# Hybrid streaming encoder on eight cores: both residual additions on VectorE, a row behind their scaling, in place of GpSimd

## The chip, the cores and the metric

The kernel runs as one program on the 8 cores of one Trainium2 chip, each core on its own share of the work and without exchange between them. The metric is the device time of the slowest core in microseconds (us). Engines are named as in the profile: PE is TensorE, DVE is VectorE, ACT is ScalarE, POOL is GpSimd, SP is SyncE; a name with q behind it is that engine's queue.

## The reference

One layer of an encoder in two sub-layers, each with a norm before and behind:

```
h = rmsnorm(x, g_pre1)
z = h @ w_in                    # columns: S5 input 512, pooling input 256, memory queries 256
gates = sigmoid(h @ w_gate + b_gate)          # three branches
merged = gates0 * (y_ssm @ w_br_ssm) + gates1 * (y_pool @ w_br_pool) + gates2 * (y_mem @ w_br_mem)
x = x + rmsnorm(merged @ w_out, g_post1)      # first residual
h2 = rmsnorm(x, g_pre2)
a, g = split(h2 @ w_ffn_up); f = (gelu(conv3(a) + b_dw) * g) @ w_ffn_down
x = x + rmsnorm(f, g_post2)                   # second residual
```

`y_ssm` is a linear recurrence over time with complex states (32 groups of 64), `y_pool` a trailing mean over 2 to 16 frames, `y_mem` attention into 256 memory tokens. The model width is 1024, the inner width of the feed-forward part 2816, and there are 2 sequences of 8192 frames and 16 short ones of 16. The change concerns the two lines that add to `x`.

## The kernel before

Each core takes a quarter of one long sequence (and two short ones) and works with features on the 128 partitions and time along the free dimension, so a tensor of width 1024 is eight rows `ot` of 128 x time. A prologue (up to about 315 us) makes the tables of the recurrence and the state at the core's first frame from all frames before it. The rest is four tiles `j` = 0 to 3 of 520, 520, 528 and 520 frames (`mains`). The order on every engine is written out by hand, with semaphores between the engines; there is no scheduler.

For tile j each engine runs `back(t)` and `ffn(t)`. `back` holds gates and branches (VectorE's `product`, line L1740, multiplies gate and branch; `halves` is a view), the merging additions on GpSimd (L1995, L2003), the output projection `out` with its norm and the first residual, then `front` of the next tile (input projection, transposes L703, attention, inputs of the scan), and the norm before the feed-forward part. `ffn` holds the up projection (VectorE's convolution L1827 and L1830), the down projection `dn`, and on GpSimd the scan of the next tile: 65 dependent steps of small additions (`scan_step`, L1900), a cast at the end (`states_out`, L1974, semaphore `s_sbf`). ScalarE may empty the first product of the down projection (L1295) only after that cast, because the scan's states lie in the same memory. The second residual of tile j is done inside `back` of tile j+1, or at the very end for the last tile.

A residual is two instructions for each row `ot`. `resid_scale` on VectorE (L1732) multiplies the projection's output `m2T` by the gain and the norm's factor `rstd` into `tf`, a ring of three rows, and counts `s_rd`. `add_resid` on GpSimd (L1985) waits for that count, adds the row of `tf` to `x` and counts `s_x2`. Who waits for `s_x2`: VectorE before it writes a row of `tf` again (`tf_place`, three rows on), ScalarE before it squares the new x for the next norm (L1011), VectorE before it makes `h2`, and SyncE before it stores y. SyncE's queue has behind that store a weight load and the load of x for tile j+2 into the same buffer (L2116).

GpSimd's `back` before, in order: second residual of the last tile, merging additions, first residual, then `pooling` of the next tile (it waits for VectorE's `front`), then the scan.

## Time and profile before

| | |
|---|---|
| median of 3 runs | 1636.33 us (1632.67 to 1709.35) |
| the profiled execution, its own time | 1635.53 us |
| its span on the slowest core (core 1) | 1634.0 us |
| spans of the other cores | 1622.3 to 1631.2 us |
| mean granted TensorE clock | 0.856 of full speed on core 1 |
| TensorE matmuls busy | 78% of the span |
| VectorE, ScalarE, GpSimd busy | 40%, 39%, 39% |

The span is from the first to the last instruction of the core. All rows below are of core 1. In a row of the timeline the first number is the start, the second the time from the first start to the last end of a group of like instructions, and in brackets stands how long the engine was idle before and what ended it.

### The profile page before, as it was taken

Reading aid. Unit: us, or ns where it says so; the run is one execution under the profiler, and the core shown is the slowest. Engines: PE = TensorE matmul, PEld = TensorE weight load, DVE = VectorE, ACT = ScalarE, POOL = GpSimd, SP = SyncE. Lnnn points to the kernel's source line nnn. Section 1 sums busy time; section 2 is a strip of 40 time slices with the busy share of each in tenths; the row PEclk is TensorE's granted clock in tenths of the full one; section 3 lists DMA queues with packets and bytes.
Section 4 is the critical chain, followed back from the end, with each engine's and each line's share of the span. In section 5 each row is a group of like instructions: output and inputs, shape, how many; then the busy total and the mean of one; then the engine's idle time right before and its main releaser. Section 6 shows DMA issues by size and latency. Waiting matters only on the chain.

```text
span 1634.0 us, 30863 instructions; the slowest of 8 cores (1622.3 to 1634.0 us)
## 1 busy us (share of the span) xinstructions
PE 1271.5 (78%) x10368; PEld 980.5 (60%) x10368; DVE 657.9 (40%) x1181; ACT 629.5 (39%) x1341; POOL 641.0 (39%) x1402
## 2 busy tenths in 40 slices
PE   4899654782089879879996895999868889968993
PEld 1466423562057657767884774878636777856783
DVE  6777835431012555303355450223454402334522
ACT  4445212330024535323445441334546623344531
POOL 1886000166602367612443775113367722440003
PEclk9999877786559779987995997979779997988997
DMA  8767879299998213332630332543203332522331
GB/s 167 106 103 111 116 107 217 84 114 129 124 170 174 78 52 130 130 110 85 222 130 1 113 131 72 177 145 122 98 27 130 106 129 102 179 82 79 130 125 73
DMA packets 33211, 191.27 MB, mean 117 GB/s; under 512 B 9056, under 2 KB 9952, under 8 KB 18656
## 3 DMA queue, kind: packets, MB, share of 16 engines
q1 hardware_dynamic: 26000, 144.73, 26.2%
q0 software_dynamic: 7056, 44.57, 21.0%
q8 instruction: 86, 1.41, 0.3%
q14 instruction: 69, 0.57, 0.1%
HBM read 224.61 MB, written 40.70 MB: 162 GB/s over the span
## 4 chain that ended last, share of the span: by engine, by line
PE 39%; POOL 25%; issue 14%; DVE 11%; DMA 5%; ACT 3%; POOLq 1%; DVEq 0%; SPq 0%; ACTq 0%
PE ps L532 27%; POOL s_ct L1900 11%; POOL s_arena L1900 10%; DMA s_wB<-wbf 3%; DVE s_wB L1369 2%; PE ps L828 2%; DMA s_wA<-wbf 2%; PE ps L826 1%; PE ps L575 1%; DVE s_arena L1732 1%; POOLq L1897 1%; PE ps L703 1%; PE ps L546 1%; PE ps L566 1%; POOL wbf L2030 1%
## 5 line engine op out<-in xcount | busy, mean ns | idle before, releaser
L532 PE MATMUL ps<-s_arena,s_wA 128*128 128x260 bf16 (+1 forms) x6784 | 836.9, 282 | 111.0 <-DVE s_arena L1819 44.1
L532 PEld LDWEIGHTS ps<-s_arena,s_wA 128*128 128x128 bf16 x6784 | 664.9, 99 | 261.0 <-issue 145.2
L1985 POOL TENSOR_TENSOR s_arena<-s_arena 128x520 f32<-128x520 f32 (+1 forms) x64 | 97.7, 1548 | 397.5 <-DVE s_arena L1732 397.5
L1900 POOL TENSOR_TENSOR s_ct<-s_arena,s_A 128x32 f32<-128x32 f32 x522 | 173.4, 332 | 72.8 <-POOL s_arena L1900 0.4
L1732 DVE SCALAR_TENSOR_TENSOR s_arena<-s_arena,s_prm,s_rstd 128x520 f32<-128x520 f32 (+1 forms) x64 | 85.8, 1387 | 270.3 <-ACT s_rstd L1034 270.3
L1900 POOL TENSOR_TENSOR s_arena<-s_arena,s_ct 128x32 f32<-128x32 f32 x522 | 154.2, 295 | 74.8
L1740 DVE SCALAR_TENSOR_TENSOR s_arena<-s_arena,ps 128x520 f32<-128x520 f32 (+1 forms) x96 | 66.9, 697 | 227.7 <-ACT s_arena L1148 136.1
L1827 DVE SCALAR_TENSOR_TENSOR s_arena<-s_arena,s_prm 128x520 f32<-128x520 f32 (+1 forms) x88 | 67.6, 768 | 182.5 <-ACT s_ahist L1286 182.5
L1148 ACT ACTIVATE s_arena<-ps,s_hbias 128x520 f32<-128x520 f32 (+1 forms) x96 | 66.5, 696 | 180.5 <-PE ps L532 180.4
L1269 ACT COPY s_arena<-s_ahist 128x2 f32<-128x2 f32 x132 | 21.0, 190 | 204.4 <-PE ps L532 202.8
L546 PE MATMUL ps<-s_sq,s_onesb 128*128 128x260 bf16 (+1 forms) x256 | 53.6, 308 | 58.3 <-ACT s_sq L1011 57.7
L1011 ACT ACTIVATE s_sq<-s_arena 128x520 bf16<-128x520 f32 (+1 forms) x128 | 78.5, 633 | 33.9 <-POOL s_arena L1985 9.9
L1281 ACT ACTIVATE s_arena<-ps,s_prm 128x520 f32<-128x520 f32 (+1 forms) x132 | 81.2, 658 | 0.0
L1295 ACT COPY s_arena<-ps 128x520 f32<-128x520 f32 (+1 forms) x32 | 18.9, 591 | 160.9 <-PE ps L532 89.6
L826 PE MATMUL ps<-s_Tm,s_arena 128*65 128x128 bf16 (+1 forms) x128 | 38.6, 301 | 53.8 <-POOL s_arena L1974 53.8
L2003 POOL TENSOR_TENSOR s_arena<-s_arena 128x520 bf16<-128x520 f32 (+1 forms) x32 | 41.2, 1288 | 91.9 <-DVE s_arena L1740 91.9
L1830 DVE SCALAR_TENSOR_TENSOR s_arena<-s_arena,s_prm 128x520 f32<-128x520 f32 (+1 forms) x88 | 67.2, 763 | 9.9 <-DVE s_arena L1827 0.9
L546 PEld LDWEIGHTS ps<-s_sq,s_onesb 128*128 128x128 bf16 x256 | 22.3, 99 | 75.6 <-issue 73.1
L566 PE MATMUL ps<-s_arena,s_wA 128*128 128x512 bf16 x192 | 48.7, 403 | 24.4 <-ACT s_arena L1308 24.2
L1175 ACT ACTIVATE s_arena<-ps 65x1024 bf16<-65x1024 f32 (+1 forms) x16 | 16.3, 1020 | 121.3 <-PE ps L828 121.3
L1819 DVE TENSOR_TENSOR s_arena<-ps,s_arena 128x520 bf16<-128x520 f32 (+1 forms) x88 | 61.1, 694 | 1.2 <-ACT s_arena L1247 0.8
L828 PE MATMUL ps<-s_Pm,s_arena 64*65 64x128 bf16 (+1 forms) x256 | 60.7, 334 | 0.0
(206 smaller groups left out, 1591.0 us busy)
## 6 DMA issues: line engine op xcount, KB each, us to landing
s_wA<-wbf SPq DMA_DIRECT2D x85, 1024.0 KB, 5.8
wbf<-wsrc POOLq DMA_DIRECT2D x22, 1024.0 KB, 20.1
s_wA<-wbf SPq DMA_DIRECT2D x32, 704.0 KB, 4.1
s_wA<-xpre POOLq DMA_DIRECT2D x12, 1024.0 KB, 11.6
s_wB<-wbf SPq DMA_DIRECT2D x20, 512.0 KB, 6.9
s_arena<-xT SPq DMA_DIRECT2D x3, 2080.0 KB, 20.2
yT<-s_arena SPq DMA_DIRECT2D x3, 2080.0 KB, 7.4
wbf<-wsrc POOLq DMA_DIRECT2D x8, 704.0 KB, 77.7
```

The costliest lines, as they stand in the source:

```text
L532: ins = pe.matmul(ap[:, hf, 0:hn], lh, rh[:, hf * hn:(hf + 1) * hn], start=kc == 0, stop=kc == kcn - 1)
L546: ins = pe.matmul(ap[:, hf, 0:hn], onesb[:], src[:, hf * hn:(hf + 1) * hn], start=kc == 0, stop=kc == 7)
L828: ins = pe.matmul(o, Sbf[r0:r0 + 64, 0:ncn, g2 * 2 + ri], Pm[r0:r0 + 64, ri, g2, :], start=False, stop=ri == 1)
L1011: ac.activation(out=sq[:, u % 3, 0:n], in_=src, func=AF.Square, scale=scale).then_inc(s_sq, 1)
L1148: ac.activation(out=halves(tA[:, ot % 4, :], t), in_=ap[:, :, 0:t["hn"]], func=AF.Tanh, scale=0.5, bias=hbias[:, br * 8 + ot:br * 8 + ot + ...
L1281: ac.activation(out=dst, in_=src, func=AF.Identity, scale=prm[:, P_WDW + jq * 3 + 2:P_WDW + jq * 3 + 3], bias=prm[:, P_BDW + jq:P_BDW + jq ...
L1732: v.scalar_tensor_tensor(out=dst[:, 0:n], in0=m2T[:, ot, 0:n], scalar=prm[:, gofs + ot:gofs + ot + 1], in1=rstd[:, i % 2, 0:n], op0=ALU.mu ...
L1740: v.scalar_tensor_tensor(out=halves(dst, t), in0=halves(tA[:, ot % 4, :], t), scalar=1.0, in1=ap[:, :, 0:hn], op0=ALU.add, op1=ALU.mult).t ...
L1827: m = mark(v.scalar_tensor_tensor(out=cb[:, HC:W], in0=ab[:, HC - 1:W - 1], scalar=wd[1], in1=cb[:, HC:W], op0=ALU.mult, op1=ALU.add))
L1830: v.scalar_tensor_tensor(out=cb[:, HC:W], in0=ab[:, HC - 2:W - 2], scalar=wd[0], in1=cb[:, HC:W], op0=ALU.mult, op1=ALU.add).then_inc(s_c2, 1)
L1900: step(po_.tensor_tensor(out=out, in0=a, in1=b, op=op))
L1985: po_.tensor_tensor(out=x[:, ot, 0:n], in0=x[:, ot, 0:n], in1=tf[:, u % 3, 0:n], op=ALU.add).then_inc(s_x2, 1)
```

## The change

Both additions move from GpSimd to VectorE. A new `resid_add` does for one row what a turn of `add_resid` did, with the same wait on `s_rd` and the same count of `s_x2`. At the output projection and at the end it stands one row behind `resid_scale`; inside `back` of the next tile it takes the place of VectorE's bare wait on `s_rd` in front of each product. `add_resid` and its three calls are gone from GpSimd's program. Shapes, types, buffers and semaphores stay.

```diff
--- before.py
+++ after.py
@@ -1732,6 +1732,13 @@
             v.scalar_tensor_tensor(out=dst[:, 0:n], in0=m2T[:, ot, 0:n], scalar=prm[:, gofs + ot:gofs + ot + 1],
                                    in1=rstd[:, i % 2, 0:n], op0=ALU.mult, op1=ALU.mult).then_inc(s_rd, 1)
 
+        def resid_add(t, which, ot):
+            n = t["n"]
+            x = xb_of(t)
+            u = tf_at[(which, t["j"], ot)]
+            v.wait_ge(s_rd, rd_count(which, t["j"]) - 7 + ot)
+            v.tensor_tensor(out=x[:, ot, 0:n], in0=x[:, ot, 0:n], in1=tf[:, u % 3, 0:n], op=ALU.add).then_inc(s_x2, 1)
+
         def product(t, br, ot):
             j, hn = t["j"], t["hn"]
             freed(v, ("g", j, br, ot))
@@ -1750,7 +1757,7 @@
                 if j:
                     if ot < 7:
                         resid_scale(mains[j - 1], "dn", ot + 1)
-                    v.wait_ge(s_rd, rd_count("dn", j - 1) - 7 + ot)
+                    resid_add(mains[j - 1], "dn", ot)
                 product(t, 1, ot)
 
             def chunk_columns():
@@ -1800,6 +1807,9 @@
                 make_h(hT, xb_of(nt), nt["n"], 0, "in", j + 1)
             for ot in range(8):
                 resid_scale(t, "out", ot)
+                if ot:
+                    resid_add(t, "out", ot - 1)
+            resid_add(t, "out", 7)
             if j + 1 < NM:
                 front(mains[j + 1])
             full_wait(v, ("out", j, 7))
@@ -1879,6 +1889,9 @@
             ffn(t)
         for ot in range(8):
             resid_scale(mains[-1], "dn", ot)
+            if ot:
+                resid_add(mains[-1], "dn", ot - 1)
+        resid_add(mains[-1], "dn", 7)
 
     pwr = [sm[:, 14 + i, :] for i in range(9)]
     pwi = [sm[:, 23 + i, :] for i in range(9)]
@@ -1976,18 +1989,8 @@
                     step(ins)
             ins.then_inc(s_sbf, 1)
 
-        def add_resid(t, which):
-            n = t["n"]
-            x = xb_of(t)
-            for ot in range(8):
-                u = tf_at[(which, t["j"], ot)]
-                po_.wait_ge(s_rd, rd_count(which, t["j"]) - 7 + ot)
-                po_.tensor_tensor(out=x[:, ot, 0:n], in0=x[:, ot, 0:n], in1=tf[:, u % 3, 0:n], op=ALU.add).then_inc(s_x2, 1)
-
         def back(t):
             j, n = t["j"], t["n"]
-            if j:
-                add_resid(mains[j - 1], "dn")
             for ot in range(8 if j else 0):
                 u = tf_at[("b2", j, ot)]
                 freed(po_, ("b", j, 1, ot))
@@ -2001,7 +2004,6 @@
                 po_.wait_ge(s_ma, 8 * j + ot + 1)
                 freed(po_, ("b", j, 0, ot))
                 po_.tensor_tensor(out=mgT[:, ot, 0:n], in0=m2T[:, ot, 0:n], in1=tf[:, u % 3, 0:n], op=ALU.add).then_inc(s_mg, 1)
-            add_resid(t, "out")
             if j + 1 < NM:
                 pooling(mains[j + 1])
 
@@ -2067,7 +2069,6 @@
         for t in mains:
             back(t)
             ffn(t)
-        add_resid(mains[-1], "dn")
 
     def scan_count(j):
         return sum(len(t["segs"]) for t in mains[:j + 1])
```

VectorE at the output projection of tile 0, from making `hT` of the next tile (L1610) to `front` (L1672), before and now:

```order
 L1610 SCALAR_TENSOR_TENSOR s_arena<-s_arena,s_prm,s_rstd 128x520 x8
-L1732 SCALAR_TENSOR_TENSOR s_arena<-s_arena,s_prm,s_rstd 128x520 x8
+L1732 SCALAR_TENSOR_TENSOR s_arena<-s_arena,s_prm,s_rstd 128x520 x2
+L1740 TENSOR_TENSOR s_arena<-s_arena 128x520
+L1732 SCALAR_TENSOR_TENSOR s_arena<-s_arena,s_prm,s_rstd 128x520
+L1740 TENSOR_TENSOR s_arena<-s_arena 128x520
```

The pair of the last two lines repeats to the end of the eight rows, with two additions last, and L1672 follows. The addition is L1740 in the new numbering, the product L1747. Eight instructions have become sixteen.

VectorE inside `back` of tile 1, where the last rows of tile 0's second residual stand among the products, before:

```order
L1732 SCALAR_TENSOR_TENSOR s_arena<-s_arena,s_prm,s_rstd 128x520
L1740 SCALAR_TENSOR_TENSOR s_arena<-s_arena,ps 128x520
L1732 SCALAR_TENSOR_TENSOR s_arena<-s_arena,s_prm,s_rstd 128x520
L1740 SCALAR_TENSOR_TENSOR s_arena<-s_arena,ps 128x520 x2
L1760 TENSOR_SCALAR s_arena<-ps 128x4x65x2 x2
```

And now:

```order
L1732 SCALAR_TENSOR_TENSOR s_arena<-s_arena,s_prm,s_rstd 128x520
L1740 TENSOR_TENSOR s_arena<-s_arena 128x520
L1747 SCALAR_TENSOR_TENSOR s_arena<-s_arena,ps 128x520
L1732 SCALAR_TENSOR_TENSOR s_arena<-s_arena,s_prm,s_rstd 128x520
L1740 TENSOR_TENSOR s_arena<-s_arena 128x520
L1747 SCALAR_TENSOR_TENSOR s_arena<-s_arena,ps 128x520
L1740 TENSOR_TENSOR s_arena<-s_arena 128x520
L1747 SCALAR_TENSOR_TENSOR s_arena<-s_arena,ps 128x520
L1767 TENSOR_SCALAR s_arena<-ps 128x4x65x2 x2
```

Each product has an addition in front of it, and the last addition stands behind the seventh product.

GpSimd from the end of tile 1's scan to the start of tile 2's, before:

```order
L1974 CAST s_arena<-s_arena 128x2080
L1985 TENSOR_TENSOR s_arena<-s_arena 128x520 x8
L1995 TENSOR_TENSOR s_arena<-s_arena 128x520 x8
L2003 TENSOR_TENSOR s_arena<-s_arena 128x520 x8
L1985 TENSOR_TENSOR s_arena<-s_arena 128x520 x8
L1930 COPY s_arena<-s_phist 128x2x15 x3
L1935 TENSOR_TENSOR s_arena<-s_arena 128x2x570
```

And now:

```order
L1987 CAST s_arena<-s_arena 128x2080
L1998 TENSOR_TENSOR s_arena<-s_arena 128x520 x8
L2006 TENSOR_TENSOR s_arena<-s_arena 128x520 x8
L1943 COPY s_arena<-s_phist 128x2x15 x3
L1948 TENSOR_TENSOR s_arena<-s_arena 128x2x570
```

Both groups of eight additions of L1985 are gone from GpSimd; the rest of its order is as it was.

## Rows read from the trace of the kernel before

**Rows 1.** The page: busy time of each engine, and the chain that ended last

```profile
PE 1271.5 (78%) x10368; PEld 980.5 (60%) x10368; DVE 657.9 (40%) x1181; ACT 629.5 (39%) x1341; POOL 641.0 (39%) x1402
PE 39%; POOL 25%; issue 14%; DVE 11%; DMA 5%; ACT 3%; POOLq 1%; DVEq 0%; SPq 0%; ACTq 0%
```

**Rows 2.** Lines L1732, L1985 and L1777 alone, duration min/median/max

```profile
L1732 DVE SCALAR_TENSOR_TENSOR s_arena<-s_arena,s_prm,s_rstd x64: 752/1770/1877, 535.8 to 1621.4; 128x520 f32<-128x520 f32 x48, 128x528 f32<-128x528 f32 x16
...
L1985 POOL TENSOR_TENSOR s_arena<-s_arena x64: 1272/1684/1764, 536.7 to 1624.3; 128x520 f32<-128x520 f32 x48, 128x528 f32<-128x528 f32 x16
...
L1777 DVE TENSOR_TENSOR s_arena<-s_arena x8: 691/694/748, 362.9 to 398.6; 128x520 f32<-128x520 f32 x8
```

**Rows 3.** Timeline round tile 0's output projection: start, us, what, idle before

```profile
535.83 11.64 DVE L1732 SCALAR_TENSOR_TENSOR s_arena<-s_arena,s_prm,s_rstd 128x520 f32<-128x520 f32 x8 [12.49 <-ACT s_rstd L1034]
547.39 1.29 DVE L1672 TENSOR_SCALAR s_arena<-ps 128x520 f32<-128x520 f32 x2
...
536.73 13.12 POOL L1985 TENSOR_TENSOR s_arena<-s_arena 128x520 f32<-128x520 f32 x8 [19.34 <-DVE s_arena L1732]
...
577.34 0.33 POOL L1953 COPY s_arena<-s_Sst 128x32 f32<-128x32 f32 x1 [0.31 <-POOL s_phist L1941]
...
548.22 4.09 PE L703 MATMUL ps<-s_identb,s_arena 128*65 128x128 bf16 x32 [1.69 <-DVE s_arena L1672]
```

**Rows 4.** End of tile 1's scan, and all waits of ScalarE on it

```profile
701.27 1.92 POOL L1974 CAST s_arena<-s_arena 128x2080 bf16<-128x2080 f32 x1 [0.19 <-POOL s_Sst L1961]
...
ACT s_arena L1295 <- POOL s_arena L1974: 71.3, 3, 30.7
```

**Rows 5.** Timeline of tile 3's output projection

```profile
1457.73 11.60 DVE L1732 SCALAR_TENSOR_TENSOR s_arena<-s_arena,s_prm,s_rstd 128x520 f32<-128x520 f32 x8 [19.42 <-ACT s_rstd L1034]
...
1458.63 13.07 POOL L1985 TENSOR_TENSOR s_arena<-s_arena 128x520 f32<-128x520 f32 x8 [18.91 <-DVE s_arena L1732]
...
1460.44 0.64 ACT L1011 ACTIVATE s_sq<-s_arena 128x520 bf16<-128x520 f32 x1 [2.96 <-POOL s_arena L1985]
```

**Rows 6.** Timeline of the last additions and the store behind them

```profile
1611.59 11.59 DVE L1732 SCALAR_TENSOR_TENSOR s_arena<-s_arena,s_prm,s_rstd 128x520 f32<-128x520 f32 x8 [41.81 <-ACT s_rstd L1034]
...
1612.49 13.06 POOL L1985 TENSOR_TENSOR s_arena<-s_arena 128x520 f32<-128x520 f32 x8 [140.79 <-DVE s_arena L1732]
...
1625.64 0.34 SPq L2121 DMA_DIRECT2D yT<-s_arena  x1
```

**Rows 7.** Timeline of tile 0's second residual, inside tile 1

```profile
737.71 1.43 DVE L1732 SCALAR_TENSOR_TENSOR s_arena<-s_arena,s_prm,s_rstd 128x520 f32<-128x520 f32 x2 [58.74 <-ACT s_rstd L1034]
744.62 1.45 DVE L1732 SCALAR_TENSOR_TENSOR s_arena<-s_arena,s_prm,s_rstd 128x520 f32<-128x520 f32 x1
769.02 0.70 DVE L1740 SCALAR_TENSOR_TENSOR s_arena<-s_arena,ps 128x520 f32<-128x520 f32 x1 [20.97 <-ACT s_arena L1148]
769.64 0.75 DVE L1732 SCALAR_TENSOR_TENSOR s_arena<-s_arena,s_prm,s_rstd 128x520 f32<-128x520 f32 x1
773.67 0.70 DVE L1740 SCALAR_TENSOR_TENSOR s_arena<-s_arena,ps 128x520 f32<-128x520 f32 x1 [0.87 <-ACT s_arena L1148]
...
772.95 1.28 POOL L1985 TENSOR_TENSOR s_arena<-s_arena 128x520 f32<-128x520 f32 x1 [1.12 <-DVE s_arena L1732]
```

**Rows 8.** Timeline of VectorE: prices of back-to-back instructions

```profile
398.01 1.36 DVE L1777 TENSOR_TENSOR s_arena<-s_arena 128x520 f32<-128x520 f32 x2
...
584.97 0.76 DVE L1827 SCALAR_TENSOR_TENSOR s_arena<-s_arena,s_prm 128x520 f32<-128x520 f32 x1 [2.68 <-ACT s_ahist L1286]
585.84 0.76 DVE L1830 SCALAR_TENSOR_TENSOR s_arena<-s_arena,s_prm 128x520 f32<-128x520 f32 x1
```

**Rows 9.** Loading of tile 2's input and its first reader

```profile
781.62 0.33 SPq L2116 DMA_DIRECT2D s_arena<-xT  x1
...
DMA to landing us min/median/max: 10.3/10.3/10.3
...
798.37 0.63 ACT L1011 ACTIVATE s_sq<-s_arena 128x528 bf16<-128x528 f32 x1
```

## The prediction

> **What bounds the kernel now.** I read the page first, then the chain that ended last, and then the timeline of each engine round the places that the change touches. The page has VectorE and GpSimd busy 40% and 39% of the span and TensorE 78% [rows 1], so neither engine is short of time on the whole. The chain says more: it runs through TensorE for 39% and through GpSimd for 25% [rows 1]. A busy share of 39% with a quarter of the chain means that GpSimd holds the others up in a few places. The reader is to see which.
>
> The one that costs most is the scan of the next tile. It starts at 577.34 [rows 3], ends with the cast at 701.27 [rows 4], and ScalarE, which may not empty the first product of the down projection before that, waits 71.3 us for it in the three tiles that have a next one [rows 4]. So from tile 0 to tile 2 whatever makes the scan start earlier makes all that follows earlier, one for one, and the scan starts when VectorE has come through its residual scalings and then `front`. The other two places are tile 3's output projection, where the squares of ScalarE follow the additions one by one [rows 5], and the end, where the store of y is issued at 1625.64, 0.1 us behind the last addition [rows 6].
>
> **The residual as it runs now.** A scaling (L1732) takes 0.752 us at its least and 1.770 in the median, an addition on GpSimd (L1985) 1.272 and 1.684 [rows 2]. The least of a scaling is what it takes with GpSimd idle: 0.75 at 769.64, and two in 1.43 at 737.71; beside an addition it takes 1.45 [rows 7]. So the two engines hold each other up, and eight pairs take 11.56 us of VectorE (535.83 to 547.39) and end on GpSimd 14.02 us after the first scaling began [rows 3]. The Trainium skill ("SBUF — State Buffer", "Who interferes with whom") says that a VectorE instruction with two SBUF inputs and a GpSimd instruction that reads SBUF exclude each other for the whole instruction. By that rule alone a pair would take 0.75 + 1.28 = 2.03 us and eight 16.2; the trace has 1.67 a pair (13.12 over 8), so the rule's direction agrees and its size doesn't. The sum below doesn't use it.
>
> **Price of the new form.** The added instruction is not new to this trace: L1777 is the same addition on VectorE, 128x520 f32 from two f32 operands in SBUF, at 0.694 us [rows 2]. What counts back to back is the step from one start to the next. Two scalings in 1.43 with 0.75 for the second give a step of 0.68 [rows 7]; two additions in 1.36 with 0.69 for the second give 0.67 [rows 8]. A pair is then **1.35 us**. From below the step behind an addition could be the 0.62 that stands between the product at 769.02 and the scaling at 769.64 [rows 7], a pair of 1.30. From above, an instruction that waits for the very one in front of it starts 0.87 after it (584.97 to 585.84) [rows 8]; with that wait exposed in both steps a pair is 1.74. The new code puts one other instruction between a scaling and its addition, so each wait should be over when it is reached, and I take 1.35, from the rows with the same operands and no wait on the instruction in front.
>
> **Output projection of tiles 0 to 2** (three times). VectorE now needs 8 x 1.35 = 10.8 us where it needed 11.56 before it comes to L1672: **0.76 us** each. Does it get through? TensorE's transposes (L703) wait for L1672, 1.69 us in tile 0 [rows 3], so the 0.76 fits inside that wait and moves them as a whole. Behind them everything as far as the scan follows in a chain. GpSimd loses eight additions here, but it then waited for `front` anyway: its own copy and add come later. Sum 3 x 0.76 = 2.3 us. With 1.30 a pair it is 3 x 1.16 = 3.5.
>
> **Output projection of tile 3.** No next tile stands between, and the last addition is what ScalarE's last square waits for. Now it ends 1458.63 + 13.07 - 1457.73 = 13.97 us after the first scaling [rows 5]. In the new order the last addition starts after eight scalings and seven additions, 8 x 0.68 + 7 x 0.67 = 10.13, and ends at 10.13 + 0.69 = 10.82. **3.1 us** off. ScalarE's square takes 0.64 [rows 5] against a pair of 1.35, so it isn't late next. With 1.30 a pair it is 3.5.
>
> **The last additions.** The same eight pairs at the end: 1612.49 + 13.06 - 1611.59 = 13.96 now [rows 6], 10.82 then: **3.1 us**, and the store follows the last addition as it does now. SyncE queues its three small stores behind that store, and they move with it.
>
> **Second residual of tiles 0 to 2**, inside the next tile. Here an addition goes in front of each product. Now a step is a scaling of 1.45 beside GpSimd and a product of 0.62, 2.07 us at most [rows 7]; then scaling, addition and product take 0.68 + 0.67 + 0.62 = 1.97. No difference, and four of the eight rows lie there. From the fifth on VectorE waits for ScalarE, 20.97 us at 769.02 [rows 7], and the additions fit into such gaps. The last addition is the one delayed: on GpSimd it ends at 772.95 + 1.28 = 774.23; on VectorE it stands behind the seventh product, which starts at 773.67, and ends near 773.67 + 0.62 + 0.69 = 774.98 [rows 7]. SyncE holds the store of y for it, and behind that a weight load and the load of tile 2's input, issued at 781.62, landed 10.3 us later at 791.9, first read at 798.37 [rows 9]. That is 6.4 us of cover for a delay of 0.8: **nothing**. Without the cover it would cost 0.8 us in each of two tiles.
>
> **Sum:** 2.3 + 3.1 + 3.1 = 8.5 us, off the profiled execution's 1635.5 (span 1634.0 and 1.5 round it): 1627.0. The median of the runs shown lies 0.8 above that execution, so **1627.8 us**, 0.5% faster. A measurement of this kernel can't well tell less than about 2% from no change.
>
> **Rivals.** (a) *No overlap between the instructions.* If each starts only when the one in front has ended, a pair costs 0.75 + 0.69 = 1.44 us, the three output projections gain 11.56 - 11.5 = nothing, and the two tails gain 13.96 - 11.5 = 2.4 each: 1636.3 - 4.9 = 1631.4. Against it speak the two scalings in 1.43. The Trainium skill ("VectorE: DVE Perf Modes", "The DRAIN you can't avoid") has this as a rule: the next VectorE operation doesn't start until the pipe is empty. The steps of 0.68 and 0.67 in this trace go against it as far as the reported ends do.
> (b) *The gain of tiles 0 to 2 is lost on the way to the scan*, since TensorE or ScalarE is late there next; the tails alone give 6.2: 1630.1. For it: VectorE idles several times in that stretch. Against it: TensorE's wait for L1672.
> (c) *Slower.* The waits of each addition for its scaling and of the fourth scaling on for the buffer that an addition must free (the buffers rotate by three) are all exposed, a pair costs 1.74. Then the output projections of tiles 0 to 2 get longer, 8 x 1.74 = 13.9 against 11.56, 2.4 us late to the scan in each of three, 7.1 us, and the tails are as long as now: 1643.4. It ends on the slower side from 1.57 us a pair, where 3 x (11.56 - 8p) + 2 x (13.96 - 8p) is zero. Before, GpSimd's additions ran beside the scalings; in one queue nothing runs beside them, and that is the one way in which this change can cost time.
> (d) *It doesn't do what it says*: a scaling's 1.7 us isn't due to GpSimd but to the buffers, and nothing moves: 1636. Against it: 0.75 at 769.64.
>
> **Chances.** Forecast 0.70; (a) 0.11; (b) 0.09; (c) 0.05; (d) 0.05. The range: below, 10.5 us off (1.30 a pair) gives 1625.8, and the two lower runs shown lie 3.7 us apart, so 1620; above, (a), (b) and (d) with as much spread, so 1638. (c) is left out. No case reaches 33 us, which is what 2% is: within 2% 0.97; I leave 0.01 for faster and 0.02 for slower by over that, for (c) together with a late load.
>
> **What would show it.** Right: sixteen instructions in 10.8 us at the output projections and at the end, scalings at 0.75 us everywhere, the addition at 0.69, scans that start 0.8, 1.5 and 2.3 us earlier than now, the last store some 8.5 us earlier, no wait of ScalarE for tile 2's input. Wrong: steps of 0.75 or 0.87 between VectorE's instructions (a, c), TensorE waiting for something else than L1672 at the transposes (b), or a scan that itself got longer or shorter, which nothing in the sum provides for.

## The result, and the profile after

The changed kernel takes 1622.55 us (median of 4 runs, lowest 1620.84), the kernel before 1635.76 on the same chip: a ratio of **0.9922, interval [0.9899, 0.9945]**, 12.8 us less by the ratio. Run again beside two variants it gave 1622.84 and 0.9918 [0.9904, 0.9933]. The forecast was 1627.8 with a range of 1620 to 1638; the gain was forecast at 8.5 us.

The profiled execution took 1623.26 us, its slowest core 1621.7 (1634.0 before). The median core is the better measure of what one edit is worth, since cores differ by some 10 us in when they come to tile 0's output projection: the median of the cores' spans went from 1629.25 to 1618.4, **10.8 us** less. In experiments 5 and 7 pairs of cores had a lower granted clock (0.84 to 0.85) than the others and set the time of most runs, so these two are read by their stages.

The page of the changed kernel, its busy times and its chain of waits, against [rows 1]:

```profile
PE 1270.5 (78%) x10368; PEld 980.5 (60%) x10368; DVE 655.2 (40%) x1245; ACT 630.4 (39%) x1341; POOL 543.6 (34%) x1338
...
PE 38%; POOL 25%; issue 15%; DMA 9%; DVE 7%; ACT 4%; POOLq 1%; DVEq 0%; SPq 0%; ACTq 0%
```

GpSimd is busy 97.4 us less. VectorE has 64 instructions more and is busy 2.7 us **less**. Its share of the chain falls from 11% to 7%, that of DMA rises from 5% to 9%, which experiment 9 comes back to. GpSimd keeps its 25%: that is the scan, which nothing here touched. The lines of the scaling (L1732) and of the new addition (L1740) alone, with durations min/median/max in ns, against [rows 2]:

```profile
L1732 DVE SCALAR_TENSOR_TENSOR s_arena<-s_arena,s_prm,s_rstd x64: 746/754/769, 532.8 to 1611.1; 128x520 f32<-128x520 f32 x48, 128x528 f32<-128x528 f32 x16
...
L1740 DVE TENSOR_TENSOR s_arena<-s_arena x64: 684/692/701, 534.2 to 1612.4; 128x520 f32<-128x520 f32 x48, 128x528 f32<-128x528 f32 x16
```

A scaling no longer takes 1.77 us but 0.754, all 64 of them. That is why VectorE's busy time fell: its scalings went from 85.8 to 47.6 us (38.2 less), the additions brought 43.9, and the other 8.4 of -38.2 + 43.9 - 8.4 = -2.7 are for the most part (some 7.6) time in which two instructions overlap, since each starts before the reported end of the one in front.

The timeline of tile 0's output projection on core 3, against [rows 3] (start, us, what, idle time before):

```profile
532.81 1.43 DVE L1732 SCALAR_TENSOR_TENSOR s_arena<-s_arena,s_prm,s_rstd 128x520 f32<-128x520 f32 x2 [12.49 <-ACT s_rstd L1034]
534.16 0.69 DVE L1740 TENSOR_TENSOR s_arena<-s_arena 128x520 f32<-128x520 f32 x1
534.77 0.76 DVE L1732 SCALAR_TENSOR_TENSOR s_arena<-s_arena,s_prm,s_rstd 128x520 f32<-128x520 f32 x1
535.44 0.69 DVE L1740 TENSOR_TENSOR s_arena<-s_arena 128x520 f32<-128x520 f32 x1
...
543.07 1.29 DVE L1672 TENSOR_SCALAR s_arena<-ps 128x520 f32<-128x520 f32 x2
543.90 4.04 PE L703 MATMUL ps<-s_identb,s_arena 128*65 128x128 bf16 x32 [0.39 <-DVE s_arena L1672]
...
572.97 0.69 POOL L1966 COPY s_arena<-s_Sst 128x32 f32<-128x32 f32 x1 [0.31 <-POOL s_phist L1954]
```

Read the steps from start to start. A scaling is followed after 0.67 us (534.77 to 535.44), an addition after **0.61** (534.16 to 534.77), so a pair is 1.28 and not 1.35. L1672 comes 10.26 us after the first scaling (11.56 in [rows 3]), 1.30 less, and TensorE's wait for it shrinks by the same 1.30, from 1.69 to 0.39. The scan's first copy comes 40.16 us after the first scaling where it came 41.51: 1.35 less. The whole gain is handed through.

Tile 3's output projection and the last additions with the store, same core, against [rows 5] and [rows 6]:

```profile
1452.45 1.43 DVE L1732 SCALAR_TENSOR_TENSOR s_arena<-s_arena,s_prm,s_rstd 128x520 f32<-128x520 f32 x2 [19.43 <-ACT s_rstd L1034]
...
1454.64 0.64 ACT L1011 ACTIVATE s_sq<-s_arena 128x520 bf16<-128x520 f32 x1 [2.44 <-DVE s_arena L1740]
1455.92 0.64 ACT L1011 ACTIVATE s_sq<-s_arena 128x520 bf16<-128x520 f32 x1 [0.64 <-DVE s_arena L1740]
...
1461.49 1.30 DVE L1740 TENSOR_TENSOR s_arena<-s_arena 128x520 f32<-128x520 f32 x2
...
1602.77 1.43 DVE L1732 SCALAR_TENSOR_TENSOR s_arena<-s_arena,s_prm,s_rstd 128x520 f32<-128x520 f32 x2 [41.81 <-ACT s_rstd L1034]
...
1613.20 0.34 SPq L2122 DMA_DIRECT2D yT<-s_arena  x1
```

ScalarE's squares now come every 1.28 us (1454.64 to 1455.92), still held by the additions and idle 0.64 before each: ScalarE isn't late next. The last addition ends 1461.49 + 1.30 - 1452.45 = 10.34 us after the first scaling (13.97 before), and the store is issued 10.43 us after it (14.05 before).

**Where the time went, by stages.** The execution is cut at the events that the prediction uses; each number is the median of the 8 cores' stage in one execution, in us. "out" is the first scaling of a tile's output projection, "second" the first scaling of its second residual.

```
stage                                    before   after   difference
start to out, tile 0                     530.76  531.00    +0.24
out to next scan, tile 0                  41.51   40.16    -1.35
out to next scan, tile 1                  45.65   44.18    -1.47
out to next scan, tile 2                  42.34   40.30    -2.04
out to second, tile 3                    153.86  150.22    -3.64
second to store of y, tile 3              14.06   10.43    -3.63
the three scans, start to cast           373.19  373.60    +0.41
cast to second, tiles 0, 1, 2            108.95  108.98    +0.03
second, tile 0, to out, tile 1           103.98  104.37    +0.39
second, tile 1, to out, tile 2           103.79  104.69    +0.90
second, tile 2, to out, tile 3           101.92  101.18    -0.74
```

The five stages that the change was expected to shorten give 12.1 us. All others together give back about 1.3 of them in the median core. Part of several rows is TensorE's clock and not the edit; the part on the prediction takes it out.

### The profile page after: what moved, and what is told of

Read it like the earlier page. It is cut to its first block, busy times and chain, and to the rows that moved or that the text cites. A ratio compares the mean times of both kernels' runs of the same rounds, so it can differ in the third digit from the quotient of the medians.

```text
span 1621.7 us, 30839 instructions; the slowest of 8 cores (1611.9 to 1621.7 us)
## 1 busy us (share of the span) xinstructions
PE 1270.5 (78%) x10368; PEld 980.5 (60%) x10368; DVE 655.2 (40%) x1245; ACT 630.4 (39%) x1341; POOL 543.6 (34%) x1338
## 4 chain that ended last, share of the span: by engine, by line
PE 38%; POOL 25%; issue 15%; DMA 9%; DVE 7%; ACT 4%; POOLq 1%; DVEq 0%; SPq 0%; ACTq 0%
PE ps L532 24%; POOL s_ct L1913 11%; POOL s_arena L1913 10%; DMA s_wB<-wbf 5%; PE ps L828 2%; DMA s_wA<-wbf 2%; PE ps L566 2%; PE ps L575 2%; PE ps L826 1%; DMA yT<-s_arena 1%; POOLq L1910 1%; DMA s_arena<-wsrc 1%; PE ps L546 1%; PE ps L703 1%; DVE s_wB L1369 1%
## 5 line engine op out<-in xcount | busy, mean ns | idle before, releaser
L1747 DVE SCALAR_TENSOR_TENSOR s_arena<-s_arena,ps 128x520 f32<-128x520 f32 (+1 forms) x96 | 66.9, 697 | 226.8 <-ACT s_arena L1148 109.0
L1732 DVE SCALAR_TENSOR_TENSOR s_arena<-s_arena,s_prm,s_rstd 128x520 f32<-128x520 f32 (+1 forms) x64 | 47.6, 755 | 270.3 <-ACT s_rstd L1034 270.3
L1998 POOL TENSOR_TENSOR s_arena<-s_arena 128x520 f32<-128x520 f32 (+1 forms) x24 | 31.0, 1290 | 259.4 <-DVE s_arena L1747 259.4
L1247 ACT ACTIVATE s_arena<-s_arena 128x520 bf16<-128x520 f32 (+1 forms) x88 | 59.0, 670 | 5.3 <-DVE s_arena L1840 5.3
```

Of the source, the lines that this page charges most:

```text
L1247: ins = ac.activation(out=tb[:, o, 0:n0], in_=cbuf[jq % 2][:, HC:HC + n0], func=AF.Gelu)
L1747: v.scalar_tensor_tensor(out=halves(dst, t), in0=halves(tA[:, ot % 4, :], t), scalar=1.0, in1=ap[:, :, 0:hn], op0=ALU.add, op1=ALU.mult).t ...
```

## The experiments

Nine other kernels ran, and the change and one of the nine once more. All of them compute what the reference does. Where I speak of stages I mean the table's, and medians of cores.

### 1. The output projections alone

```
             for ot in range(8):
                 resid_scale(t, "out", ot)
+                if ot:
+                    resid_add(t, "out", ot - 1)
+            resid_add(t, "out", 7)
...
-            add_resid(t, "out")
```

> Only the first residual's additions (output projection, four tiles) go to VectorE; those of the second residual and the last eight stay on GpSimd. Theory: what is gained is the pair of scaling and addition at 1.28 us in one queue instead of 1.7 in two that hold each other up, and it is gained only where the additions are on the path. So the first scaling of an output projection to the start of the next scan gets shorter by 1.3 to 2.0 us in tiles 0 to 2 (41.5, 45.65 and 42.3 before, medians over the cores), output projection to last residual of tile 3 by 3.6 (153.9 before), and the last scaling to the store stays at 14.06: 8.5 us in all. Rival (the 13 us are mostly freed time of GpSimd in the second residual, inside the next tile): those stages stay and this run gains under 4 us.

Measured: 1627.36 us (one run; the kernel before 1637.4 beside it), 10.0 less. Stages: 40.31, 43.97 and 40.29 to the scans of tiles 0 to 2 (1.2, 1.7 and 2.05 less), 149.88 in tile 3 (4.0 less), and the end at 14.06 as before. So the gain of tiles 0 to 2 does arrive at the scan, and each term is larger than forecast, not smaller.

### 2. The last additions alone

```
             resid_scale(mains[-1], "dn", ot)
+            if ot:
+                resid_add(mains[-1], "dn", ot - 1)
+        resid_add(mains[-1], "dn", 7)
...
-        add_resid(mains[-1], "dn")
```

> Only the eight additions behind the very last down projection go to VectorE. Theory: first scaling to the store's issue 14.06 before, 10.4 here, everything else as before, 3.6 us less in all. Rival (the store is held by its transfer or by SyncE and not by the additions): the stretch shortens but the end of the span behind the store lengthens, and the total stays.

Measured: 1632.45 us (one run), 4.9 below the median of before. The last stage is 10.43 us as in the full change, the others are those of before (41.80, 45.64, 42.19 and 153.83). What the stage shows is 3.63 us; the rest of the 4.9 is the spread of single runs. From the store's issue to the end of the span it took 9.5 us against 8.5 before, but 9.5 as well in experiment 1, whose end is that of before: the rival, a longer end behind the store, isn't borne out.

### 3. The second residual of tiles 0 to 2 alone

```
                     if ot < 7:
                         resid_scale(mains[j - 1], "dn", ot + 1)
-                    v.wait_ge(s_rd, rd_count("dn", j - 1) - 7 + ot)
+                    resid_add(mains[j - 1], "dn", ot)
...
-            if j:
-                add_resid(mains[j - 1], "dn")
```

> Only the second residual's additions of tiles 0 to 2 (inside the next tile) go to VectorE; the output projections and the last eight stay on GpSimd. Theory: no gain, since VectorE had idle time there and TensorE sets the pace; the last addition comes 0.8 to 1.4 us later, the store of y and the loads behind it too, and in some cores TensorE waits up to 2 us for a weight load. First scaling of the second residual to first scaling of the output projection: 104.0 and 103.8 us before, 104.2 to 104.7 here; total between 0 and 2 us slower, ratio 1.000 to 1.001. Rival (these additions give part of the gain, the 2 us that the output projections and the end don't account for): total 2 us faster, ratio 0.999 or less.

Measured: ratio **0.9992 [0.9972, 1.0013]** (1636.87 us, 10 runs). The store of y comes 0.7, 1.4 and 0.7 us later after its first scaling (37.20, 37.34 and 37.21 against 36.51, 35.92 and 36.51). A third of the moved work changes nothing that can be measured.

### 4. All but the second residual of tiles 0 to 2

The edits of experiments 1 and 2 together.

> The additions of the output projections and the last eight go to VectorE; the second residual's of tiles 0 to 2 stay on GpSimd. Theory: all of the gain and none of the late store: 12.1 us less than before, ratio 0.9925, and the stages from second residual to output projection back at 104.0 and 103.8 us. Rival (the second residual's additions are worth 2 us on VectorE): 1.5 to 3 us slower than the change as it was made, ratio 0.994.

Measured: 1622.84 us, ratio **0.9910 [0.9896, 0.9925]** (6 runs), against 0.9922 for the full change. The five stages are 40.15, 43.98, 40.31, 149.88 and 10.43. All of the gain is here. The stage from tile 1's second residual to tile 2's output projection was expected back at 103.8; it stayed at 104.49, so the second residual isn't what lengthens it ("Other stages" below has what does).

### 5. Each addition right behind its own scaling

Against the changed kernel:

```
                 resid_scale(t, "out", ot)
-                if ot:
-                    resid_add(t, "out", ot - 1)
-            resid_add(t, "out", 7)
+                resid_add(t, "out", ot)
```

and the same for the last tile.

> The changed kernel, but at the output projections and at the end each addition stands directly behind its own scaling instead of a row behind. Theory (a wait for the instruction in front is exposed and costs 0.2 us a pair, as between the convolution's two instructions): a pair takes 0.87 + 0.61 = 1.48 us instead of 1.28, eight pairs 11.8 instead of 10.3, 1.6 us more in each of five places, 8 us slower than the changed kernel, some 5 faster than before. Rival (the wait costs nothing, since VectorE has finished by then): pair 1.28, total as the changed kernel.

Measured: 1639.05 us, ratio 1.0006 [0.9974, 1.0037], and 1629.83 in the profiled execution, the lowest of the ten. By stages: 41.76, 45.90 and 41.89 to the scans, 151.12 in tile 3, 12.34 at the end, together 7.7 us more than the change and 4.4 less than before. The total doesn't show those 4.4, for the reason given with the result. The last additions of this kernel on core 0, timeline:

```profile
1606.93 0.76 DVE L1732 SCALAR_TENSOR_TENSOR s_arena<-s_arena,s_prm,s_rstd 128x520 f32<-128x520 f32 x1 [41.81 <-ACT s_rstd L1034]
1607.80 0.70 DVE L1740 TENSOR_TENSOR s_arena<-s_arena 128x520 f32<-128x520 f32 x1
1608.41 0.75 DVE L1732 SCALAR_TENSOR_TENSOR s_arena<-s_arena,s_prm,s_rstd 128x520 f32<-128x520 f32 x1
...
1619.27 0.34 SPq L2118 DMA_DIRECT2D yT<-s_arena  x1
```

The addition that waits for the instruction right in front of it starts 0.87 us behind it, not 0.67; the scaling behind it still comes after 0.61. A pair is 1.48, and 8 x 1.48 = 11.8 is no better than the 11.56 of before, so the gain of tiles 0 and 1 is gone, and most of tile 2's. **The row between a scaling and its addition is worth 0.2 us a pair.** This is the exposed wait of rival (c), in one of its two steps. In tile 3 the stage grew by 0.9 us and not by 1.6: from the first scaling to the first L1610, which makes the input of the up projection, it takes 15.09 us against 13.53 in the change, 1.56 more; the 0.7 come back behind it, as in experiment 7.

### 6. Five buffers in the ring instead of three, additions on GpSimd

```
-            if u >= 3:
-                s, k = tf_rel[u - 3]
+            if u >= 5:
+                s, k = tf_rel[u - 5]
...
-            return tf[:, u % 3, :]
+            return tf[:, u % 5, :]
```

> The kernel before, additions on GpSimd, with the ring of scaled rows five long instead of three. Theory (the two engines hold each other up on the chip, not through the ring): scalings beside additions still at 1.77 us in the median, eight pairs as before, output projection to scan 41.5, 45.65, 42.3, end 14.06, total as before. Rival (a scaling waits for a free buffer): scalings at 0.75 us and 0.68 apart for the first five, output projection to scan shorter by over 1 us.

Measured: 1635.16 us (one run; 1636.18 before), stages 41.81, 45.65, 42.12, 153.50 and 14.05. The scaling's line alone:

```profile
L1732 DVE SCALAR_TENSOR_TENSOR s_arena<-s_arena,s_prm,s_rstd x64: 751/1770/1869, 535.6 to 1621.2; 128x520 f32<-128x520 f32 x48, 128x528 f32<-128x528 f32 x16
```

Still 1770 ns in the median. The buffers aren't the cause of the long scalings.

### 7. The two engines one after the other, additions on GpSimd

In the last tile all eight scalings are written in place into the projection's rows instead of the ring, and GpSimd's first addition waits for the eighth scaling.

```
-            dst = tf_place((which, j, ot))
+            dst = m2T[:, ot, :] if t is mains[-1] else tf_place((which, j, ot))
...
-                po_.wait_ge(s_rd, rd_count(which, t["j"]) - 7 + ot)
+                po_.wait_ge(s_rd, rd_count(which, t["j"]) - (0 if t is mains[-1] else 7 - ot))
+                src = m2T[:, ot, 0:n] if t is mains[-1] else tf[:, u % 3, 0:n]
...
```

> The kernel before with, in the last tile only, all eight scalings ahead of the first addition: they are written in place into the projection's rows, and GpSimd's additions wait for the last one. So the two engines never run beside each other there. Theory (hold-up by each other): scalings at 0.75 us, eight in 5.5; additions at 1.28, eight in about 10.0; first scaling to the store 15.7 us instead of 14.06, output projection of tile 3 to last residual 155.5 instead of 153.9. Rival (these instructions are slow for another reason, such as where their operands lie): scalings stay at 1.4 to 1.8 us, eight in 11.6, and the stretch is over 21 us.

Measured at the end of core 0, timeline (its one run took 1646.25 us, with core 0's span at 1631.0):

```profile
1605.82 5.46 DVE L1732 SCALAR_TENSOR_TENSOR s_arena<-s_arena,s_prm,s_rstd 128x520 f32<-128x520 f32 x8 [41.74 <-ACT s_rstd L1034]
1611.43 9.93 POOL L1986 TENSOR_TENSOR s_arena<-s_arena 128x520 f32<-128x520 f32 x8 [144.30 <-DVE s_arena L1732]
1621.45 0.34 SPq L2122 DMA_DIRECT2D yT<-s_arena  x1
```

Eight scalings in 5.46 us where they took 11.59, and eight additions in 9.93 where they took 13.06 [rows 6]. Experiment 6 has ruled out the buffers. The edit also changes where the scalings write, but that isn't it: in the changed kernel they write to the ring as before, and all 64 take 0.754. What is left is that the two engines work at once. The two lengthen each other: that is **shown** by experiments 6 and 7 and the changed kernel together. Apart they need 15.6 us to the store, together 14.1: what is lost to each other is less than what is won by working at once. Putting one engine's work behind the other's made it worse; what helped was to take GpSimd out of the pair.

In tile 3's output projection the stage grew by 0.4 us, where 1.6 were expected. The cost came as expected and something else came back. Core 0, from the first scaling to the making of the next input (L1610), and the rest of the stage (us, busy time of each engine, granted clock, DMA share, GB/s):

```profile
1451.57 5.46 DVE L1732 SCALAR_TENSOR_TENSOR s_arena<-s_arena,s_prm,s_rstd 128x520 f32<-128x520 f32 x8 [19.36 <-ACT s_rstd L1034]
1461.07 0.64 ACT L1011 ACTIVATE s_sq<-s_arena 128x520 bf16<-128x520 f32 x1 [0.60 <-POOL s_arena L1986]
1470.32 5.46 DVE L1610 SCALAR_TENSOR_TENSOR s_arena<-s_arena,s_prm,s_rstd 128x520 bf16<-128x520 f32 x8 [13.29 <-ACT s_rstd L1034]
...
1470.32:1605.82 135.50, 125.78 (x1072) 102.62 (x1072) 52.41 (x74) 56.83 (x130) 0.00 (x0) 0.97 0.30 106
```

And the rest of the stage before, from L1610 on, core 1:

```profile
1474.89:1611.59 136.70, 126.51 (x1072) 103.07 (x1072) 52.40 (x75) 56.84 (x130) 0.00 (x0) 0.96 0.29 105
```

To L1610 it is 18.75 us against 1474.89 - 1457.73 = 17.16 before [rows 5]: 1.59 more, the 1.6 of the expectation, with ScalarE's squares held by the additions as before (0.60 idle). Behind L1610 the same work took 1.20 less, and its granted clock was a little higher, 0.97 against 0.96.

### 8. The rows of the second residual pulled together

Against the changed kernel, ahead of the fifth product the scalings and additions of rows 4 to 7 in one go:

```
-                if j:
-                    if ot < 7:
-                        resid_scale(mains[j - 1], "dn", ot + 1)
-                    resid_add(mains[j - 1], "dn", ot)
+                for o in (range(4, 8) if ot == 4 else range(ot, ot + 1) if ot < 4 else ()) if j else ():
+                    if o < 7:
+                        resid_scale(mains[j - 1], "dn", o + 1)
+                    resid_add(mains[j - 1], "dn", o)
```

> The changed kernel, but inside the next tile the last scalings and additions of the second residual (rows 4 to 7) stand ahead of the fifth product, in the 20 us in which VectorE waits for ScalarE there. Theory: the store of y is issued some 20 us earlier (first scaling to store 36.5 before and 37.2 in the change, about 16 here), the loads behind it are never late, and the stages from second residual to output projection fall from 104.4 and 104.7 to 103.9 and 103.8: 1.3 us faster than the change, ratio to the kernel before 0.991. Rival (the store and the load of x now collide with the weight loads that stand nearer): the same stages lengthen by 1 us or more.

Measured: 1622.36 us, ratio 0.9914 [0.9884, 0.9944]; run again beside the change, 1625.79 and 0.9931 [0.9914, 0.9948] against 0.9918 for the change. No gain. The store queue of core 0 in tile 1:

```profile
742.79 0.34 SPq L2122 DMA_DIRECT2D yT<-s_arena  x1
766.96 0.32 SPq L2109 DMA_DIRECT2D s_wA<-wbf  x1
767.38 0.38 SPq L2117 DMA_DIRECT2D s_arena<-xT  x1
```

The store goes out 12.8 us after its first scaling instead of 37, and the load of the next input waits 24 us longer all the same: a weight load stands between them and waits for a buffer.

### 9. The weight load ahead of the input load

The after profile has waits of TensorE for a weight load that the kernel before has on one core only. SyncE's queue of the changed kernel on core 3, tile 1 (timeline), and TensorE's waits for that load in the same stretch (total us, times, longest):

```profile
770.14 0.34 SPq L2122 DMA_DIRECT2D yT<-s_arena  x1
770.64 0.32 SPq L2109 DMA_DIRECT2D s_wA<-wbf  x1
779.34 0.33 SPq L2117 DMA_DIRECT2D s_arena<-xT  x1
779.82 0.33 SPq L2109 DMA_DIRECT2D s_wB<-wbf  x1
```

```profile
PE ps L532 <- DMA s_wB<-wbf: 0.9, 1, 0.9
```

The chain that ended last goes through it too (start, us, what):

```profile
770.14 9.12 DMA yT<-s_arena
...
779.82 13.77 DMA s_wB<-wbf
```

The input load may not start before the store of y has landed, 9.1 us, since it overwrites that buffer; the small weight load (s_wB) stands behind it, is under way at the same time, and lands 13.8 us after its issue, when TensorE already waits. In the profile before one core of eight had such a wait (0.7 us); after the change five have it in tile 1 (0.4 to 1.0) and three in tile 2 (0.7 to 2.0). The chain takes this way in tile 2 as well, 47 us of store and weight load in both together, 2.9% of the span and most of the rise of DMA's share.

The later store isn't the whole cause of these waits. The executions that keep the second residual on GpSimd have one to five of them in these two tiles (experiments 1, 2 and 4 five each, up to 1.4 us, and experiment 2 runs the kernel before up to its very end); those that move it, with SyncE's order as it is and the rows not pulled together, have five to eight (the change eight and seven, experiment 3 six). The one wait in the kernel before is the low end of a spread. The edit:

```
             if j:
                 store_y(mains[j - 1])
-            load_weights(1)
+            load_weights(2 if 1 <= j < NM - 1 else 1)
...
-            load_weights(5 + (2 if j + 1 < NM else 0) + 19 + 1)
+            load_weights((4 if 1 <= j < NM - 1 else 5) + (2 if j + 1 < NM else 0) + 19 + 1)
```

> The changed kernel with one edit in SyncE's order: in tiles 1 and 2 the small weight load (s_wB) that stood behind the load of the next tile's input is issued ahead of it. Theory, the late load is real: the input load waits until the store of y has landed (9.1 us), the weight load waits behind it, and so the 0.7 us by which the second residual's last addition is now later reaches TensorE, which waited 0.4 to 2.0 us for s_wB on five cores of eight. With this edit these waits are gone on every core, the stage from the second residual to the next output projection shrinks by 0.3 to 0.7 us in tile 1 and from a largest value of 106.3 to below 104.8 us in tile 2, and the median core span falls by about 1 us, the slowest one by up to 3. Rival, the waits are only where a slack shows and TensorE is held next by something else: the waits go and the stages keep their lengths. Second rival, the input load, now later by the time of a weight load, is missed by ScalarE's squares: a wait of L1011 for s_x of 1 us or more appears and the kernel is slower.

Measured: 1625.52 us, ratio 0.9933 [0.9914, 0.9952]. SyncE's queue on core 3:

```profile
768.27 0.82 SPq L2109 DMA_DIRECT2D s_wB<-wbf  x1
775.27 0.33 SPq L2117 DMA_DIRECT2D s_arena<-xT  x1
```

No core waits for s_wB in either tile. But ScalarE now waits for the input on three cores of eight, 0.4 to 1.5 us, a wait that no other execution here has after tile 0. Core 0:

```profile
796.99 0.64 ACT L1011 ACTIVATE s_sq<-s_arena 128x528 bf16<-128x528 f32 x1 [1.45 <-DMA s_arena<-xT]
```

The longest stage from tile 1's second residual to tile 2's output projection falls from 106.3 to 104.6, but its median stays (104.69 after, 104.49 here), and the kernel isn't faster (2.7 us above the change of experiment 10, with intervals that overlap). The waits were real on the cores that had them, but the stages keep their median, as the first rival has it, and the second rival came too: the cover of 6.4 us that the input load had was used up on these three cores. What the edit removes in one place it adds in another, and neither is larger than what this kernel's measurement can show.

### 10 and 11. The change, and kernel 8, once more

> The changed kernel itself once more, beside the two others of this call, so that they are compared on the same chip. Expected by every theory: 1622.5 us and a ratio of 0.992 to the kernel before, waits of TensorE for s_wB of 0.4 to 2 us on about half of the cores in tiles 1 and 2.

> The kernel with the rows of the second residual pulled together once more (additions and scalings of rows 4 to 7 ahead of the fifth product), beside the change. In its first profile no core waited for s_wB and the median core span was 1615.6 against 1618.4 us. Theory, late load: the same again, median run 1 to 2 us below the changed kernel's of this call. Rival, it is noise between builds: no difference beyond 0.5 us.

Measured beside experiment 9: 1622.84 us and 0.9918 [0.9904, 0.9933] for the change, with waits for s_wB on four cores; 1625.79 and 0.9931 [0.9914, 0.9948] for kernel 8, with one wait of 0.4 us. That the kernel without the waits came out 3 us above the one with them says how far such small terms can be told: not at all. Experiments 4 and 8 gave ratios of 0.9910 and 0.9914 against 0.9922 and 0.9918 for the change, within each other's intervals: no version tried can be told from the change as faster.

## Why the prediction held, and where its steps missed

**What bounds the kernel: right.** The scan's start, tile 3's squares and the last store were the three places, and all of the gain lies in them (experiments 1, 2 and 4).

**What can be told apart: too pessimistic.** The prediction held that a difference under about 2% can't well be told from none. The interval here, 0.9899 to 0.9945, leaves out 1 with 0.8%.

**Price of the pair: the direction right, the size off by 5%.** The prediction took 0.68 + 0.67 = 1.35 and named 1.30 as the lower end; the runs show 0.67 + 0.61 = 1.28, below that end. The failed step is "two additions in 1.36 with 0.69 for the second give 0.67": the second addition of [rows 8] was one of those that L1777 has up to 748 ns [rows 2]. Looked at one by one the two lasted 0.695 and 0.743, and 1.36 - 0.74 = 0.62. The grouped row carries the duration of the one that happened to be longer. The other row, 0.62 behind the product [rows 7], had the right number.

**Price of the old pair: read as an average.** The prediction has 1.67 us a pair from 13.12 over 8, which is 1.64, and 1.45 for a scaling beside GpSimd. Neither is the step. The first scalings run before GpSimd has begun; once both engines work, one pair follows the other after 1.70, as ScalarE's squares show, which wait for the additions one by one: the first starts at 1460.44 [rows 5] and the next is

```profile
1462.14 0.64 ACT L1011 ACTIVATE s_sq<-s_arena 128x520 bf16<-128x520 f32 x1 [1.06 <-POOL s_arena L1985]
```

No term of the sum used it, since that went by the whole lengths of 11.56 and 13.97.

**Output projection of tiles 0 to 2: 0.76 each forecast, 1.35, 1.47 and 2.04 measured.** With 1.28 a pair, 11.56 - 10.26 = 1.30 each. That is tile 0 to within 0.05. In tile 1 the two cores of the changed kernel that have the granted clock of before in that stage (0.66) need 44.35 us against 45.65, 1.3 less; the other six have 0.69 to 0.75 and 43.9 to 44.3. In tile 2 the eight scalings took 11.72 to L1672 and take 10.39, 1.33 less. The other 0.7 are seen in the rows. First, core 5, from VectorE's work behind the attention (L1717) to the next tile's front (L1632), before:

```profile
1180.69 0.83 DVE L1717 TENSOR_SCALAR s_arena<-ps 128x390 f32<-128x390 f32 x1 [1.24 <-PE ps L748]
1181.70 1.27 DVE L1717 TENSOR_SCALAR s_arena<-ps 128x390 f32<-128x390 f32 x2 [0.18 <-issue]
1183.00 1.27 DVE L1632 TENSOR_TENSOR s_arena<-s_arena 128x1068 f32<-128x1068 f32 x1
```

and after:

```profile
1175.54 1.92 DVE L1717 TENSOR_SCALAR s_arena<-ps 128x390 f32<-128x390 f32 x3 [1.24 <-PE ps L748]
1177.49 1.27 DVE L1632 TENSOR_TENSOR s_arena<-s_arena 128x1068 f32<-128x1068 f32 x1
```

Before, 2.31 us from the first L1717 to L1632 with a gap that waits for nothing; after, 1.95: 0.36 less. What removed the gap is open. Second, TensorE's clock. The 18 us from the first scaling and the 22 behind them (us, busy time of each engine, granted clock, DMA share, GB/s), before on core 0:

```profile
1143.77:1161.77 18.00, 15.87 (x135) 13.51 (x134) 14.39 (x12) 5.23 (x8) 13.46 (x9) 0.90 0.32 118
1161.77:1183.77 22.00, 14.55 (x138) 7.49 (x136) 8.98 (x13) 18.41 (x32) 3.24 (x2) 0.50 0.00 1
```

and after, on core 0:

```profile
1149.49:1167.49 18.00, 16.15 (x140) 13.70 (x138) 13.06 (x20) 6.60 (x11) 0.00 (x0) 1.00 0.38 147
1167.49:1189.49 22.00, 12.94 (x133) 7.03 (x132) 10.51 (x17) 17.48 (x29) 3.45 (x3) 0.58 0.00 1
```

Before, the granted clock is at its full 2.4 GHz for most of the first stretch and at its half, 1.2 GHz, for all of the second (0.50). After, it is full through the first and reaches into the second (0.58). Core 5 of the same execution didn't get that:

```profile
1146.34:1164.34 18.00, 16.78 (x139) 13.86 (x138) 13.06 (x20) 6.57 (x11) 0.00 (x0) 0.88 0.34 120
1164.34:1186.34 22.00, 13.63 (x135) 7.15 (x133) 10.29 (x16) 17.55 (x29) 3.24 (x2) 0.50 0.00 1
```

It needed 40.67 us for the stage where core 0 needed 40.27: **0.40 us** that go with the clock. 1.33 + 0.36 + 0.40 = 2.1 against the 2.07 that core 0 gained. Why the clock fell later I can't tell: ahead of it stands TensorE's wait for L1672, 0.54 us instead of 1.87, but on core 5 as well. This was read, not tested.

**Tile 3 and the end: 3.1 each forecast, 3.6 each measured.** 8 x 0.67 + 7 x 0.61 + 0.69 = 10.32 against 13.97, 3.65. Only the price again. The sentences on who follows (ScalarE's squares, the store) were right.

**Second residual: "nothing" came out (0.9992), its reason was half right.** The store was expected 0.8 us later and was 0.7 to 1.4. The cover that I named, 6.4 us ahead of the input's first reader, was there. But I looked for cover at the input load alone and only mentioned the weight load: SyncE's weight load *behind* the input load had almost none, and up to 2.0 us of wait came up on single cores, some of which come up without the move as well. It stayed unmeasurable (experiments 3 and 9), but the queue that a step is moved past wasn't followed to its end.

**Other stages.** The prediction had nothing for them. The largest, from the second residual of tile 1 to the output projection of tile 2, has a median of 103.8 in the kernel before and 104.7 in the change. The granted clock and the waits of experiment 9 tell the cases apart. In order: the kernel before, core 0; experiment 2, core 2, which runs the same program up to here; the change, core 2; the change again (experiment 10), core 5:

```profile
1039.98:1143.77 103.79, 102.71 (x841) 84.51 (x839) 34.50 (x46) 44.55 (x65) 31.46 (x24) 0.92 0.44 148
1048.30:1152.95 104.65, 103.57 (x841) 84.79 (x839) 34.49 (x47) 44.51 (x65) 31.41 (x24) 0.90 0.44 145
1041.15:1145.59 104.44, 103.36 (x841) 84.66 (x839) 36.14 (x54) 44.54 (x65) 20.98 (x17) 0.90 0.43 142
1045.18:1148.97 103.79, 102.72 (x841) 84.53 (x839) 36.11 (x54) 44.55 (x65) 20.96 (x17) 0.92 0.46 147
```

Where no such wait comes on top, the stage takes 103.8 at 0.92 with either order, and from 104.2 to 104.7 at 0.90 with either: the edit by itself doesn't lengthen it. What goes with the longer stage is the lower granted clock, with TensorE busy 0.6 to 0.9 longer for the same matmuls. The level isn't spread evenly: 0.92 stands on 26 of 40 cores in the five executions whose output projections have the old order (before, experiments 2, 3, 6 and 7), and on 6 of 56 in the seven that have the change's. Why is open. The same stage one tile later goes the other way: 101.9 at 0.90 before, and 100.7 to 100.9 at 0.91 to 0.92 on four cores after. So the median of a stage mixes the edit with the level that each core met, and stages of two kernels are best compared on cores with the same granted clock.

**The sum.** Forecast 8.5; by the five stages 12.1, of which 2.7 more are the step of 0.61 and 0.9 tiles 1 and 2; 1.3 come back elsewhere: 10.8 in the median core. The forecast of 1627.8 is 5.2 us above the median: 2.3 from this, 1.4 because the slowest core stood 4.7 us above the median core before and 3.3 after, and 1.5 from the place of the profiled execution among the runs (0.8 below their median before, 0.7 above after). The last two are chance, and larger than the error of the sum.

**The rivals.** (a) *No overlap*, 1.44 a pair: refuted, 1.28. The steps of 0.67 and 0.61 lie below the durations 0.754 and 0.692. The Trainium skill ("VectorE: DVE Perf Modes", "The DRAIN you can't avoid") says that the next operation doesn't start until the pipe has emptied, and also that one that isn't held starts earlier; the prediction took the first half alone. The trace agrees with the second half as far as reported ends go: with no wait on the instruction in front the next starts 0.08 before its end. With such a wait it starts 0.11 past that end, 0.87 behind the start of the one in front (experiment 5). (b) *The gain is lost on the way*: refuted by experiment 1. (c) *Exposed waits*: not in this order of rows; with the order of experiment 5 one of the two waits is exposed, and that costs 7.7 us of the gain. It needed both waits to end on the slower side. (d) *The buffers, not GpSimd*: refuted by experiment 6, and by the scalings of 0.754 in the changed kernel, which has the same three buffers.

The Trainium skill ("SBUF — State Buffer", "Who interferes with whom") says that a VectorE instruction with two inputs in SBUF contends with a GpSimd instruction that reads SBUF, and calls the ports that they share an exclusive lock. Held for the whole instruction, as the prediction took it, this would have eight pairs take as long together as apart. The trace agrees with the contention and not quite with that size: apart 5.46 + 9.93 = 15.4 us (experiment 7), together 13.97, and with both engines at work a step of 1.70 against 0.67 + 1.24 = 1.91 apart.

## What to carry to other kernels

When two engines alternate over the same rows and each takes twice its time there, ask what one of them would need alone for both: here VectorE does scaling and addition in 1.28 us, less than its scaling alone took beside GpSimd (1.70 from start to start). Keep one instruction between a result and its reader on the same engine; without it 7.7 of the 12.1 us were gone. Price back-to-back instructions by their starts one by one, never by a group's duration less a median; of a moved transfer follow the queue to what stands behind it; and before a few tenths of a stage are given to an edit, look at the granted clock of that stage on each core.

## What the runs showed that I had not expected

- The step behind an addition is 0.61 us and behind a scaling 0.67, whatever follows, on the same 128x520 f32.
- A wait for the instruction directly in front costs VectorE 0.20 us more than the same wait with one instruction between (0.87 against 0.67).
- The two engines' loss to each other isn't even, since both end up in the same step: GpSimd's addition goes from a step of 1.24 to 1.70 (a third more), VectorE's scaling from 0.67 to 1.70 (two and a half times).
- The order of a large and a small load on one queue didn't change how long the small one is under way. On core 3 in tile 1 the 0.5 MB weight load landed 13.8 us after its issue behind the 2 MB input load, and 13.8 us after it when issued ahead (experiment 9). What changed is when it was issued, 1.0 us behind the store of y instead of 9.7, and that the input load, over the eight cores, took 13.3 to 15.3 us to land instead of 9.8 to 11.1.
